# First hybrid mixer: z's halves in banks of their own, y transposed ahead of z's last quarter, taps at other places

## What is computed (cut to the part that the change touches)

Two transformer blocks on x of 1 x 256 x 1024, all in float32. The change lies in the first block's first mixer. It projects u to a convolution branch (31 causal taps on 1,024 channels) and to z, xbc and dt of a state-space branch with two chunks of 128 tokens, and multiplies both branches by w_out.

## Time and profile before

| what | us |
|---|---|
| median of 3 runs | 3261.25 |
| lowest and highest | 3259.14, 3262.81 |
| profiled execution: own time | 3260.16 |
| profiled execution: span | 3258.4 |
| PE busy / DVE busy / ACT busy, whole span | 3196.7 / 2257.7 / 1862.8 |
| PE in the chain that ended last | 88% |

### The profile page before, as it was taken

The page is one execution under the profiler, slowest core; times in us unless marked ns, Lnnn a source line. Parts: engine busy times, 40 slices in busy tenths (PEclk is TensorE's granted clock), DMA queues, the critical chain, the costliest instruction groups (busy, mean ns, idle before and its releaser), DMA issues.

```text
span 3258.4 us, 40388 instructions
## 1 busy us (share of the span) xinstructions
PE 3196.7 (98%) x16131; PEld 2653.7 (81%) x16131; DVE 2257.7 (69%) x2676; ACT 1862.8 (57%) x2461; POOL 24.7 (1%) x44
## 2 busy tenths in 40 slices
PE   9999999999999999999999999999999999999998
PEld 7888588887988878888788887887888888888886
DVE  5559865655446565656655657567899898998998
ACT  5442354544545445646444456564777777777775
POOL 1000000000000000000000000000000000000000
PEclk9999999999999999999999999999999999999999
DMA  9453264664527344534564444336999999999994
GB/s 320 140 175 129 90 228 154 207 200 148 155 78 251 133 173 162 181 130 155 169 207 167 165 160 155 138 122 227 354 364 354 361 356 352 361 355 359 357 353 181
DMA packets 379769, 718.89 MB, mean 221 GB/s; under 512 B 12659, under 2 KB 152321, under 8 KB 379472
## 3 DMA queue, kind: packets, MB, share of 16 engines
q1 hardware_dynamic: 376432, 705.87, 61.1%
q0 software_dynamic: 3056, 10.62, 0.9%
q10 hardware_dynamic: 112, 0.05, 0.0%
HBM read 715.44 MB, written 1.05 MB: 220 GB/s over the span
## 4 chain that ended last, share of the span: by engine, by line
PE 88%; DVE 7%; ACT 3%; issue 1%; DVEq 0%; DMA 0%; SPq 0%; ACTq 0%
PE duo L1038 14%; PE duo L1040 14%; PE duo L1039 14%; PE acc L1038 8%; PE acc L1040 8%; PE acc L1039 8%; PE aux L1038 2%; PE aux L1039 2%; PE aux L1040 2%; PE duo L551 1%; PE duo L550 1%; PE duo L552 1%; PE aux L550 1%; PE aux L551 1%; PE aux L552 1%
## 5 line engine op out<-in xcount | busy, mean ns | idle before, releaser
L1638 DVE TENSOR_TENSOR weights_split<-w,weights_split 128x1024 fp32r<-128x1024 f32 x672 | 790.7, 1221 | 95.8 <-ACT weights_split L1617 94.3
L1617 ACT ACTIVATE weights_split<-w 128x1024 fp32r<-128x1024 f32 x672 | 675.2, 1053 | 242.8 <-PE duo L1040 162.6
L1038 PE MATMUL duo<-weights_split,u_high 128*128 128x512 f32 x1776 | 698.2, 393 | 1.7 <-DVE weights_split L1638 1.7
L1040 PE MATMUL duo<-weights_split,u_low 128*128 128x512 f32 x1776 | 692.6, 390 | 0.0
L1039 PE MATMUL duo<-weights_split,u_high 128*128 128x512 f32 x1776 | 691.8, 390 | 0.0
L424 DVE TENSOR_TENSOR w_low<-w,w_high 128x1024 fp32r<-128x1024 f32 x304 | 368.2, 1224 | 301.2 <-ACT w_high L415 300.0
L1160 DVE TENSOR_TENSOR weights_split<-w,weights_split 128x1024 fp32r<-128x1024 f32 x320 | 377.3, 1222 | 267.2 <-ACT weights_split L1148 267.0
L415 ACT ACTIVATE w_high<-w 128x1024 fp32r<-128x1024 f32 x304 | 318.4, 1057 | 326.0 <-PE aux L1040 88.2
L1148 ACT ACTIVATE weights_split<-w 128x1024 fp32r<-128x1024 f32 x320 | 320.8, 1054 | 238.6 <-PE duo L1040 139.7
L1038 PEld LDWEIGHTS duo<-weights_split,u_high 128*128 128x128 f32 x1776 | 333.9, 188 | 71.0 <-issue 3.3
L1040 PEld LDWEIGHTS duo<-weights_split,u_low 128*128 128x128 f32 x1776 | 333.6, 188 | 70.7
(11 more groups left out here) (431 smaller groups left out, 5060.9 us busy)
## 6 DMA issues: line engine op xcount, KB each, us to landing
w<-in_ffn_w_dram SPq DMA_DIRECT2D x130, 1024.0 KB, 7.7
w<-in_moe_w_gate_dram SPq DMA_DIRECT2D x112, 1024.0 KB, 7.3
w<-in_moe_w_up_dram SPq DMA_DIRECT2D x112, 1024.0 KB, 6.7
w<-in_moe_w_down_dram SPq DMA_DIRECT2D x112, 1024.0 KB, 8.2
w<-in_w_in_dram SPq DMA_DIRECT2D x92, 1024.0 KB, 7.3
w<-in_hyb_w_in_dram SPq DMA_DIRECT2D x18, 1024.0 KB, 8.2
w<-in_ffn_w_gate_dram SPq DMA_DIRECT2D x11, 1024.0 KB, 7.6
w<-in_ffn_w_up_dram SPq DMA_DIRECT2D x11, 1024.0 KB, 10.0
```

Source lines behind the costliest of these rows:

```text
L1038: pe.matmul(bank_out, x_hi, w_hi, start=first, stop=False, skip_group_check=True)
L1040: return pe.matmul(bank_out, x_lo, w_hi, start=False, stop=last, skip_group_check=True)
L1617: act.activation(units[:, place, 0, cut], src[:, cut], ACT.Copy).then_inc(sem("moe_high"), 1)
L1638: m = dve.tensor_tensor(units[:, place, 1, cut], src[:, cut], units[:, place, 0, cut], ALU.subtract)
```

```diff
--- before.py
+++ after.py
@@ -1925,19 +1925,18 @@
 
             def z_quarters(i, *quarters):
 
-                key = ("A", "z", i)
+                b = 6 + i
                 for p in quarters:
                     if p == 0:
                         place[i] = arrived().rearrange("p (t n) -> p t n", n=COLS)
-                        pair_at[key] = 1
-                    b, t = pair_banks(key)[p // 2], p // 2
+                    t = p // 2
                     if p % 2 == 0:
                         claim(b)
                     for k in range(4 * (p % 2), 4 * (p % 2) + 4):
                         m = pe.matmul(bank(b), u[:, k, t * P:(t + 1) * P], place[i][:, k, :], start=(k == 0),
                                       stop=(k == KC - 1), skip_group_check=True)
                     if p % 2:
-                        m.then_inc(bank_full(b), fill(b, key))
+                        m.then_inc(bank_full(b), fill(b, ("A", "z", i, t)))
                 if quarters[-1] == 3:
                     released("w1", z0 + i, f"bank_full{b}")
 
@@ -1990,7 +1989,7 @@
                                   xc[:, 10 + g, t * P:(t + 1) * P], start=True, stop=True)
             m.then_inc(bank_full(4), fill(4, ("A", "cb")))
             z_quarters(0, 1)
-            pe_keep_warm(7, 3)
+            pe_keep_warm(7, 2)
             pe.wait_ge(sem("xds"), at("xds", "A"))
             pe.wait_ge(sem("BT"), at("BT", "A"))
             for g in range(2):
@@ -2009,9 +2007,6 @@
                 m = pe.matmul(bank(2 + g), xc[:, 10 + g, P:T], state[:, g * 512:(g + 1) * 512],
                               start=True, stop=True)
                 m.then_inc(bank_full(2 + g), fill(2 + g, ("A", "yoff")))
-            z_quarters(1, 2, 3)
-            diagonal(1)
-
 
             def turn_y(t):
 
@@ -2024,7 +2019,6 @@
                     m.then_inc(bank_full(b), fill(b, ("A", "y", t, i)))
 
             y0 = ring_pe["w1"]
-            slots = [arrived().rearrange("p (t n) -> p t n", n=D) for _ in range(2)]
 
             def rows_y(t, *chunks):
 
@@ -2049,9 +2043,14 @@
                                   skip_group_check=True)
                 m.then_inc(bank_full(b), fill(b, key))
 
+            z_quarters(1, 2)
+            diagonal(1)
             turn_y(0)
-            rows_y(0, *range(KC))
+            z_quarters(1, 3)
+            slots = [arrived().rearrange("p (t n) -> p t n", n=D) for _ in range(2)]
+            rows_y(0, 0, 1, 2, 3, 4)
             turn_y(1)
+            rows_y(0, 5, 6, 7)
             rows_y(1, 0, 1, 2, 3)
             pe.wait_ge(sem("conv_tap"), at("conv_tap", ("A half 1", TAPS - 1, 7)))
             sums(4, hc, ("A", "sum"))
@@ -2076,7 +2075,9 @@
 
             def z_out(i, t):
 
-                act_evict(("A", "z", i), t, zs[:, t, i * 512:(i + 1) * 512], ACT.Silu, "zs")
+                act.wait_ge(bank_full(6 + i), filled_at(6 + i, ("A", "z", i, t)))
+                act.activation(zs[:, t, i * 512:(i + 1) * 512], bank(6 + i), ACT.Silu)\
+                   .then_inc(sem("zs"), mark_read("zs", 6 + i, ("A", "z", i, t)))
 
             def norm_y(t):
 
@@ -2147,9 +2148,9 @@
             norm_y(0)
             exponents(1)
             z_out(0, 1)
+            turned_y(0)
             z_out(1, 1)
             act_root_table()
-            turned_y(0)
             act_feed(2)
             norm_y(1)
             act_feed(2)
@@ -2242,7 +2243,7 @@
 
             def gated(t):
 
-                dve.wait_ge(sem("zs"), at("zs", ("read", 6 + t, ("A", "z", 1))))
+                dve.wait_ge(sem("zs"), at("zs", ("read", 7, ("A", "z", 1, t))))
                 dve.tensor_tensor(y[:, t, :], y[:, t, :], zs[:, t, :], ALU.mult)\
                    .then_inc(sem("gated"), mark("gated", ("A", t)))
 
@@ -2252,10 +2253,10 @@
                 dve.tensor_scalar(y[:, t, :], y[:, t, :], rsd[:, t:t + 1], None, ALU.mult)\
                    .then_inc(sem("normed"), mark("normed", ("A", "y", t)))
 
-            taps(0, 7)
+            taps(0, 5)
             evicted(dve, "xbc_in", ("A", "xbc", 2))
             dve_conv("ssm_tap", "A", xc, xp, 12, SCONV, "ssm_conv_w", None, range(8, 12))
-            taps(7, 9)
+            taps(5, 7)
             dve.wait_ge(bank_full(5), filled_at(5, ("A", "col")))
             dve.tensor_copy(acs[:, :], bank(5)[:, 256:288]).then_inc(sem("acs"), mark("acs", "A"))
             dve.tensor_copy(BT[:, :], bank(5)[:, 0:256]).then_inc(sem("BT"), mark("BT", "A"))
@@ -2274,15 +2275,15 @@
             dve.tensor_tensor(split(xds, 16), split(xdt[:, 0, :], 16), bc(dse, 2, h64), ALU.mult)\
                .then_inc(sem("xds"), mark("xds", "A"))
             differences(0)
-            taps(9, 10)
+            taps(7, 8)
             weighted(0)
             for t in range(NT):
                 V(dve.tensor_tensor(split(y[:, t, :], 16), split(xs[:, t, :], 16), bc(dskip, 2, h64), ALU.mult))
-            taps(10, 13)
+            taps(8, 12)
             diagonal(0)
             gated(0)
             differences(1)
-            taps(13, 14)
+            taps(12, 13)
             scaled(0)
             weighted(1)
             for g in range(2):
@@ -2293,8 +2294,9 @@
             was_read(3, ("A", "yoff"), "y_off")
             dve.wait_ge(sem("y_off"), latest("y_off"))
             V(dve.tensor_tensor(y[:, 1, :], y[:, 1, :], xds[:, :], ALU.add))
-            taps(14, 18)
+            taps(13, 16)
             diagonal(1)
+            taps(16, 18)
             gated(1)
             taps(18, 20)
             scaled(1)
```

## The result

The kernel after takes 3252.9 us (median of 16 executions, 3248.16 to 3258.38), the kernel before 3261.03 us (16 executions, 3255.1 to 3263.36). The ratio is 0.9976, with a 95% interval of 0.9969 to 0.9984: 5.2 to 10.1 us won.

The account below looks back on a forecast made before the run. VectorE and TensorE were taken to bound the stretch together, VectorE setting the end: 6.9 us of its idle time goes, 2 us come back, 4.7 us taken. 3261.25 - 4.7 = 3256.6 us, range 3253.8 to 3259.6.

Parts of the forecast that it names:

- VectorE and TensorE both bound the stretch: From 296 to 389 us, ahead of the column sums: both engines must come earlier, or nothing moves.
- VectorE's taps would end it: Last taps before the column sums: they end 4.5 to 5 us earlier, near 384 us, and set the end.
- the 2 us foretold: Ahead of the column sums: TensorE, having gained more than VectorE, waits about 2 us for the taps.
- both gains behind it: Up to the column sums: VectorE's taps end 4.5 to 5 us earlier, TensorE gains some 6 to 7 us.
- three waits of VectorE: VectorE's idle time for y's diagonal (4.16 us), rows of decay (1.27) and second diagonal (1.46) can go, 6.9 us in all.
- TensorE's 1.94 us wait: Two taps fewer ahead of the state's convolution ready its last four chunks before TensorE finishes the rows; 1.94 us goes.
- new waits: On VectorE: small waits at the third xbc eviction, columns of B and second gate take 2 us back.
- The eviction's wait: New VectorE wait for the third xbc eviction, about 0.8 us.
- the wait for the columns of B: New VectorE wait for the columns of B, some 0.7 us.
- the 0.5 us around the second gate: New VectorE waits around the second gate, some 0.5 us.
- the clock, should it stay up near 313 to 320 us: TensorE's clock staying up through 313 to 320 us would win about another us.
- The strongest way to the other side: Second warm-up gone, TensorE waits 2 us ahead of the sums: clock falls, z and y slow, 3269 us; slower given 0.04.

## Why the prediction was right in its mechanism and wrong in its size

The main cause: VectorE's work between the first cut tap and the last one is fixed, and the change took its idle time in there from 9.20 to 1.72 us, so the last of the 31 taps came earlier, and TensorE's column sums, which wait for it, came 7.45 us earlier, counted from the start of TensorE's first rows of decay, some 80 us ahead of them (6.28 us against an execution of the kernel before in which TensorE's clock had stayed up). In eight traces of seven kernels the distance to the sums followed that idle time to 0.3 us. The measured gain in the whole is 8.1 us between the medians, with an interval of 5.2 to 10.1: about 6.3 us are this, and the rest goes with TensorE's clock far behind the mixer, as told below.

- That VectorE and TensorE both bound the stretch, and that VectorE's taps would end it: right. TensorE waited 2.39 us ahead of the sums, about the 2 us foretold. That this size came out is luck in part, as both gains behind it were forecast too small: against the execution of the kernel before whose clock stayed up, VectorE's taps ended 6.2 us earlier and not 4.7, and TensorE's last products ahead of the sums 8.8 us and not 6 to 7. Two waits of 0.89 us for the transposed y, which the forecast did not count, went too.
- That three waits of VectorE, 4.16, 1.27 and 1.46 us, would go, 6.9 us in all: right, all three are zero.
- That TensorE's 1.94 us wait would go with two taps fewer ahead of the state's convolution: right. With these two taps alone put back the wait came back as 1.95 us and the sums 2.2 us later.
- That new waits would take 2 us back: this is the step that failed first. The eviction's wait was foretold at 0.8 us and is 0.73. But the wait for the columns of B, foretold at 0.7, is a gap of 0.14 us, and the 0.5 us around the second gate became 0.11 us (0.30 in place of 0.19 ahead of the scaling). About 1.0 us is taken back, not 2.0. An idle 0.25 us ahead of the second chunk's state term also went and was not counted. So 6.9 - 1.0 + 0.25 = 6.15 us, near the 6.28 measured with the clock up on both sides, where the forecast had 6.9 - 2.0 = 4.9 and took 4.7.
- That the clock, should it stay up near 313 to 320 us, was worth about another microsecond: right in size, but it stood outside the sum. In the trace of the kernel before the granted clock was 0.83 from 310 to 320 us, and VectorE waited 0.37 us for the columns and 1.10 us for the product of C and B; after, at 1.00, 0.14 and 0.29 us. With the 0.14 us already in the 1.0 us above, that is 0.37 + 1.10 - 0.29 = 1.2 us more. The 0.7 us foretold for the columns of B fits durations at the lower clock, carried into a kernel in which it did not fall: TensorE's two steps for these columns took 1.71 us before and 1.23 after.

Added up with the measured terms, the clock among them: 6.9 - 1.0 + 0.25 + 1.2 = 7.35 us, of the 7.45 measured in the mixer. The range's lower end allowed 7.45 us and no spread on top, while the median lies 8.1 us below that of before. The mixer shows 6.3 to 7.45 of these.

The second step that failed is a term that the sum did not have: TensorE's clock in the 2,870 us behind the mixer. In the trace of the kernel after, the stretch from the start of the sums to the end took 2865.4 us, with 6.8 us of it at 1.2 GHz; in two traces of the kernel before it took 2869.5 and 2872.3 us, with 17.1 and 23.9 us at 1.2 GHz. So the profiled spans before and after differ by 11.7 us, 7.5 of them up to the sums and 4.2 behind. The other executions agree: the clock granted on average over the span was 0.9954 in the 16 of the kernel after and 0.9946 in 38 of the kernel before, and among executions with the same average (0.994, 0.995, 0.996 or 0.997) the kernel after was shorter by 5.6 to 7.0 us, near the 6.28 us of the mixer. Of the 8.1 us, then, about 1.8 go with this clock. Either miss alone, 1.6 us in the mixer or 1.8 us behind it, would have left the time inside the range. Whether the change makes these falls rarer, or the executions fell out that way, is not shown: in one execution of the kernel before the average reached 0.997 as well, with 3255.3 us.

The strongest way to the other side, a clock that falls in the kernel after because warm-up products are gone and TensorE waits, did not come in the trace of the kernel after: the granted clock is 1.00 in every window of 10 us from 300 to 400 us, with the wait of 2.39 us. It is no empty fear: with the tap places alone the sums ran 5.41 us in place of 3.65 behind a wait of 2.66 us.

Two parts of the change need each other. The tap places alone won nothing (ratio 1.0001, interval 0.9992 to 1.0011): VectorE came earlier and waited 2.58, 1.27 and 3.04 us for TensorE in the middle. TensorE's side alone, with the old tap places, took 3256.6 us, about half of the gain; its trace has a fall of the clock, and with the 1.6 us of it taken off, an estimate, its distance to the sums makes up 4.1 of the 6.3 us. Of that side only the banks were put back by themselves: with z's two halves of a token tile again in one bank, the second waited 4.13 us for the read-out of the first, and the kernel took 3260.25 us. There z's second half started 18.5 us behind the rows of decay, no earlier than with the tap places alone (18.5 us), where the second warm-up still stands ahead of it: with a shared bank the read-out sets that start, and leaving out the warm-up wins nothing. The Trainium skill, PSUM — Partial Sum Buffer, section "PSUM bank collisions raise a hardware error", says that semaphores should guard PSUM by bank and quadrant, in the simple version by bank, and not by address. The trace shows the wait of such a guard, 4.13 us; as both halves fill the whole bank, a guard by address would have waited too. No run here shows two engines in one bank at once.

What the removal of the second warm-up is worth once the banks are apart, and what the transposes of y ahead of z's last quarter are worth, was not tried.

## What to carry to other kernels

Where two engines meet at one point, list the idle time of the one whose work is fixed, wait by wait, along its whole way there: the sum of what goes and what stays was the gain, to 0.3 us. A wait of the other engine ahead of the meeting point is no slack for its earlier steps, as long as the first engine waits for those in between (with the banks put back TensorE lost 5.92 us, a wait of 4.13 us and slower products, and all of it passed through, while 2.40 us of waiting stood at the end). And before durations are carried over, look at the granted clock of the stretch they were read from; before medians are compared to a microsecond or two, compare executions with the same average clock.

## What the hardware showed that was not expected

Behind a wait of the same length and the same instructions, TensorE's granted clock fell in two traces and stayed in two: 1.94 us in the kernel before (0.83 from 310 to 320 us) and 1.96 us with TensorE's side alone (0.74) against 1.95 us in the kernel before again and 1.95 us with two taps put back ahead of the state's convolution (both 1.00). The fall to 1.2 GHz cost 1.2 us in the one, by the distance to the sums, and 1.6 us in the other, by the start of VectorE's masked product against the kernel with two taps put back. So one profile does not tell whether a kernel has it.

The same holds over the whole network. Behind the sums, where the kernels do the same work, TensorE spent 6.8 to 23.9 us at 1.2 GHz in one to six separate stretches, most of them at the same places in several traces (near 1,620, 1,790 and 1,877 us behind the sums' start, for example); two traces of one kernel, the one before, had four and six. The work took 2865.4 us with the least of it and 2872.7 with the most.

The Trainium skill, TensorE: Matmul & The Clock Gate, section "What's actually happening", says that the number of products at the lower clock at a kernel's start differs between executions of one kernel. These traces show the like in the middle of a kernel: eight products took 1.91 us in one execution and 1.06 us in another of the same kernel.
